# A decoder layer on one core: mixer and experts in one program and one SBUF tensor

**Profiler page.** How to read it: one execution, slowest core, us unless ns; L and a number is a source line. 1 busy time by engine, 2 the same in 40 slices (tenths; PEclk the granted TensorE clock), 3 DMA queues, 4 the chain that set the end, 5 groups by cost and what they waited for, 6 DMA issues and landing times. The chain is left out here.

```text
span 970.7 us, 10906 instructions
## 1 busy us (share of the span) xinstructions
PE 834.2 (86%) x4591; PEld 529.0 (54%) x4591; DVE 335.7 (35%) x570; ACT 170.4 (18%) x304; POOL 107.2 (11%) x134
## 2 busy tenths in 40 slices
PE   4999999999989888989999762799887977856996
PEld 3877888788878775667844242333332323323442
DVE  4126666597014332353311245111101110114444
ACT  3214320000023300230011110011101001123244
POOL 0001364100200123100000001011101000000000
PEclk9999999999989998899999975799989889977998
DMA  9221222223410020226300099999999999973001
GB/s 264 60 79 31 66 67 85 66 60 112 118 45 3 11 57 23 47 68 228 102 0 1 0 365 425 416 420 419 420 420 420 420 420 422 392 278 98 0 28 65
DMA packets 71070, 170.37 MB, mean 176 GB/s; under 512 B 7978, under 2 KB 48246, under 8 KB 58597
## 3 DMA queue, kind: packets, MB, share of 16 engines
q1 hardware_dynamic: 64973, 155.90, 42.6%
q0 software_dynamic: 6048, 13.77, 4.6%
HBM read 157.56 MB, written 20.13 MB: 183 GB/s over the span
## 5 line engine op out<-in xcount | busy, mean ns | idle before, releaser
L908 PE MATMUL PB<-hT,ring 128*128 128x272 f32 x1088 | 259.4, 401 | 0.4 <-DVE hT L636 0.4
L908 PEld LDWEIGHTS PB<-hT,ring 128*128 128x128 f32 x1088 | 210.7, 194 | 45.6 <-DVE hT L636 0.5
L1752 PE MATMUL PB<-wexp,BIG 128*64 128x512 f32 x352 | 86.3, 647 | 20.6 <-issue 18.3
L1638 DVE TENSOR_TENSOR BIG<-BIG,PB 128x256 f32<-128x256 f32 x16 | 6.7, 421 | 197.7 <-ACT BIG L1460 197.7
L1752 PEld LDWEIGHTS PB<-wexp,BIG 128*64 128x64 f32 x352 | 29.2, 148 | 70.0 <-issue 69.7
L908 PE MATMUL PB<-pooled,ring 128*128 128x272 f32 x256 | 60.2, 393 | 0.9 <-DVE pooled L823 0.9
L1869 PE MATMUL PQ<-wexp,mhT 128*128 128x512 f32 x128 | 57.5, 610 | 0.0
L1150 PE MATMUL PQ<-ARBK,merged 128*128 128x512 f32 x128 | 55.2, 593 | 1.6 <-DVE merged L830 1.6
L908 PEld LDWEIGHTS PB<-pooled,ring 128*128 128x128 f32 x256 | 48.6, 190 | 11.2 <-DVE pooled L823 1.3
L1752 PE MATMUL PB<-BIG 128*64 128x512 f32 x160 | 40.0, 658 | 9.8 <-issue 9.8
L1150 PEld LDWEIGHTS PQ<-ARBK,merged 128*128 128x128 f32 x128 | 24.3, 190 | 32.2 <-issue 30.1
(11 more groups left out here) (364 smaller groups left out, 950.1 us busy)
## 6 DMA issues: line engine op xcount, KB each, us to landing
wexp<-in_expert_gate SPq DMA_DIRECT2D x11, 2048.0 KB, 25.2
wexp<-in_expert_up SPq DMA_DIRECT2D x11, 2048.0 KB, 32.2
wexp<-in_expert_down SPq DMA_DIRECT2D x11, 2048.0 KB, 33.8
ring<-in_w_in SPq DMA_DIRECT2D x34, 512.0 KB, 4.2
BIG<-in_expert_gate SPq DMA_DIRECT2D x5, 2048.0 KB, 31.8
BIG<-in_expert_up SPq DMA_DIRECT2D x5, 2048.0 KB, 36.5
BIG<-in_expert_down SPq DMA_DIRECT2D x5, 2048.0 KB, 37.1
BIG<-in_x_prompt SPq DMA_DIRECT2D x8, 512.0 KB, 11.5
```

Of the source, the lines that this page charges most:

```text
L908: last = pe.matmul(PB[n % 2][:, h, 0:HT], w, x[:, h * HT:(h + 1) * HT], start=(k == 0), stop=(k == len(ops) - 1))
L1638: v.tensor_tensor(sg[b % 2], sg[b % 2], bank[2][:, 0:DE], ALU.mult).then_inc(S["silu_ready"], 1)
L1752: last = pe.matmul(bank[2][64 * e:64 * e + 64, :].rearrange("p (q f) -> p q f", q=2), xgT[x][:, k, 64 * e:64 * e + 64], gu, start=(k == 0) ...
```

**Timings so far.**

| | before |
|---|---|
| time, median of 3 runs | 977.17 us (972.62 to 979.46) |
| the profiled execution | 972.55 us, span 970.7 us |
| TensorE (matmul) busy | 834.2 us, 86% |
| VectorE busy | 335.7 us, 35% |
| ScalarE busy | 170.4 us, 18% |
| GpSimd busy | 107.2 us, 11% |
| DMA | 170.37 MB, mean 176 GB/s |
| granted TensorE clock, mean | 0.927 of full speed |

**Task.**

```python
def decoder_layer(x, p, pool_past, shift_past, wkv_past, pos0, lp):
    h = rmsnorm(x, lp['norm_mix'])
    proj = h @ lp['w_in']
    ...                                   # pooling branch y_a, RWKV-7 branch y_b, gates
    merged = (sigmoid(gate_a) * (y_a @ lp['w_branch_a'])
              + sigmoid(gate_b) * (y_b @ lp['w_branch_b']))
    x = x + merged @ lp['w_out']          # output projection
    h = rmsnorm(x, lp['norm_ffn'])
    x = x + hier_moe(h, ...)              # top-1 of 4 groups, top-2 of its 8 experts per token
    h = rmsnorm(x, lp['norm_ple'])
    ple = sigmoid(h @ lp['w_ple_gate']) * (p @ lp['w_ple_proj'])
    return x + ple                        # followed by a last rmsnorm

def hier_moe(h, ...):
    ...
    for e in range(32):
        hid = silu(h @ e_gate[e]) * (h @ e_up[e])
        y = y + comb[:, e:e + 1] * (hid @ e_down[e])
```

**Change tried.** Both parts now hand back one function for each engine, and a single block calls the mixer's and then the experts' on each engine; what ordered them at the boundary is now semaphores (`x_normed`, `router_inputs_loaded`, and others). All large tensors are views of one SBUF tensor, `arena`. Slots 0 and 1 lie over mixer buffers that are free when the merge is done, and are loaded then. Slot 2 lies at `C_AT`, where the routing tensors are too, so its first load waits for the routing and the first gather. The residual stays at `X_AT` in place of the trip to `xd`. The embedding inputs lie in slot 1 and are loaded one block sooner, the embedding gate weights in slot 2 one block later. The gathered rows, hidden tensors and outputs of a pair have room of their own. Many semaphores of the mixer's sample part and of the experts' overflow loop are merged into counters, with the same waits.

```diff
+SLOT = 12288
+BIG_AT = SLOT + 1408
+X_AT = BIG_AT + 5 * 4 * T
+M_AT = X_AT + NTILE * D
+SMALL_AT = BIG_AT + 8 * 4 * T
+MERGED_AT = SMALL_AT + 7552
+WO_AT = MERGED_AT + KD * T
+C_AT = M_AT + 9728
+HN_AT = M_AT
+HT2_AT = HN_AT + NTILE * D
+NARENA = C_AT + SLOT
+class Arena:
+    def __init__(self, whole):
+        self.whole = whole
+    def at(self, off, shape):
+        n = math.prod(shape[1:])
+        x = self.whole[0:shape[0], off:off + n]
+        if len(shape) == 3:
+            return x.rearrange("p (a b) -> p a b", a=shape[1])
+        return x
...
@@ mixer, sync @@
-        small = load_for_experts(sp, a, kept, router_inputs_loaded)
-        sp.wait_ge(router_inputs_loaded, small)
-        sp.wait_ge(outputs_stored, counts["out"])
+        load_for_experts(sp, a, kept, router_inputs_loaded)
+        sp.wait_ge(outputs_stored, 16 * N_OUT)
         sp.wait_ge(states_stored, 32)
+        sp.wait_ge(merged_ready, KD)
...
@@ mixer, vector, norm_tile @@
-            v.tensor_scalar(HN[0:r, n, :], x0[0:r, n, :], ss[0:r, n:n + 1], None, ALU.mult)
+            v.tensor_scalar(HN[0:r, n, :], x0[0:r, n, :], ss[0:r, n:n + 1], None, ALU.mult).then_inc(x_normed, 1)
...
@@ experts @@
-    slots = [wexp[:, 0:SLOT], wexp[:, SLOT:2 * SLOT], BIG[:, 0:SLOT]]
+    slots = [arena.at(0, [P, SLOT]), arena.at(SLOT, [P, SLOT]), arena.at(C_AT, [P, SLOT])]
...
+    routing = arena.room(C_AT, C_AT + SLOT)
+    LT = routing([36, T])
+    row_hot = routing([P, 10, P])
+    rt = routing([P, 2860])
...
@@ experts, sync @@
-        for n in range(NTILE):
-            for i in range(2):
-                sp.dma_start(hd[i * T + n * P:i * T + n * P + ROWS[n], :], HN[0:ROWS[n], n, :]).then_inc(S["x_stored"], 16)
-        for n in range(NTILE):
-            sp.dma_start(tile_rows(xd, n), X1[0:ROWS[n], n, :]).then_inc(S["residual_parked"], 16)
         for b in range(2):
             load_gate_up(sp, b, b, gate_up_loaded[b])
             load_down(sp, b, b, down_loaded[b])
-        sp.wait_ge(S["x_stored"], 16 * NCHOICE)
-        sp.wait_ge(S["residual_parked"], 16 * NTILE)
-        sp.wait_ge(S["x_turned"], 2 * NTILE)
+        for n in range(NTILE):
+            sp.wait_ge(x_normed, NTILE + n + 1)
+            for i in range(2):
+                sp.dma_start(hd[i * T + n * P:i * T + n * P + ROWS[n], :], HN[0:ROWS[n], n, :]).then_inc(S["x_stored"], 16)
+        sp.wait_ge(S["table_ready"], 1)
+        sp.wait_ge(S["plan_ready"], 1)
+        sp.wait_ge(rows_gathered[0], 16)
         load_gate_up(sp, 2, 2, gate_up_loaded[2])
         load_down(sp, 2, 2, down_loaded[2])
...
         sp.wait_ge(S["block_ready"], E_PAIRS - 2)
-        sp.dma_start(WG, a["w_ple_gate"][0].rearrange("(p k) m -> p k m", k=KD)).then_inc(S["gate_weights_loaded"], 16)
-        sp.wait_ge(S["block_ready"], E_PAIRS - 1)
         for n in range(NTILE):
             src = a["p_prompt"][0, 0, n * P:(n + 1) * P, :] if n < 4 else a["p_sample"][0].rearrange("b t d -> (b t) d")
             sp.dma_start(pin[0:ROWS[n], n, :], src).then_inc(S["embeddings_loaded"], 16)
         sp.dma_start(wproj, a["w_ple_proj"][0].rearrange("(k p) m -> p k m", p=P)).then_inc(S["embeddings_loaded"], 16)
-        for n in range(NTILE):
-            sp.dma_start(X2[0:ROWS[n], n, :], tile_rows(xd, n)).then_inc(S["residual_fetched"], 16)
         sp.dma_start(gf, a["norm_final"].partition_broadcast(P)).then_inc(S["final_gain_loaded"], 16)
+        sp.wait_ge(S["block_ready"], E_PAIRS - 1)
+        sp.dma_start(WG, a["w_ple_gate"][0].rearrange("(p k) m -> p k m", k=KD)).then_inc(S["gate_weights_loaded"], 16)
...
@@ experts, tensor @@
+        pe.wait_ge(router_inputs_loaded, 16 * 7)
         for g in range(2 * NTILE):
             n, q = g // 2, g % 2
             r = ROWS[n]
+            pe.wait_ge(x_normed, NTILE + n + 1)
...
@@ program @@
-        with nc.cleanup_on_exit():
-            with ExitStack() as half:
-                mixer(nc, a, o, half, BIG[:, :], PB, PQ, bank, kept)
-        with ExitStack() as half:
-            experts(nc, a, o, half, BIG[:, :], bank, kept)
+        mix = mixer(nc, a, o, arena, PB, PQ, bank, kept, shared)
+        moe = experts(nc, a, o, ctx, arena, bank, kept, shared)
+        block = ctx.enter_context(nc.Block())
+
+        @block.sync
+        def _(sp):
+            mix[0](sp)
+            moe[0](sp)
...
```

More of the change, by code:

```diff
@@ L81, in two_halves, with room, take, mixer @@
     return bank[4][NSM * q:NSM * q + NSM, :]
-def mixer(nc, a, o, ctx, BIG, PB, PQ, bank, kept):
-    def sb(name, shape, dt=F32):
-        return ctx.enter_context(nc.sbuf_tensor(name, shape, dt))
+SLOT = 12288
[18 more added lines that the diff above has]
+        return x
+    def room(self, off, end):
+        place = [off]
+        def take(shape):
+            x = self.at(place[0], shape)
+            place[0] += math.prod(shape[1:])
+            assert place[0] <= end, (place[0], end)
+            return x
+        return take
+def mixer(nc, a, o, arena, PB, PQ, bank, kept, shared):
     def sem(name):
@@ L92, in mixer @@
     W8 = 4 * T
+    BIG = arena.at(BIG_AT, [P, 8 * W8])
+    front, side, back = arena.room(0, SLOT), arena.room(SLOT, BIG_AT), arena.room(SMALL_AT, MERGED_AT)
     slot = lambda i, n=W8: BIG[:, i * W8:i * W8 + n]
@@ L97, in mixer @@
     CW = C * 128 + 64
-    ARBK = sb("ARBK", [P, 2 * J * CW])
+    ARBK = arena.at(WO_AT, [P, 2 * J * CW])
     AR = ARBK[:, 0:J * CW].rearrange("p (j x) -> p j x", j=J)
     BK = ARBK[:, J * CW:2 * J * CW].rearrange("p (j x) -> p j x", j=J)
-    hT = sb("hT", [P, KD, T])
+    hT = front([P, KD, T])
     NU = 5
[L103 to L113, removed]
+    ring = front([P, NU, KD * P])
+    merged = arena.at(MERGED_AT, [P, KD, T])
+    zx = side([P, 2, T + 1])
+    dz = back([P, T])
+    twa = back([P, T])
+    sgd = back([P, T])
+    sga = back([P, 2, T])
+    ux = back([P, 15 + T])
+    uxs = back([P, NB, 19])
+    pt = back([P, 2, 15 + NPR + NB * 19])
+    pooled = back([P, J, T])
     mixw = merged[:, 7, 0:512].rearrange("p (g d) -> p g d", g=J)
-    cst = sb("cst", [P, NCONST])
+    cst = front([P, NCONST])
     w2z = merged[:, 5, 0:512]
     a2z = merged[:, 6, 0:512]
[L118 to L123, removed]
+    g2w = front([P, 512])
+    rows = front([46, P])
+    vec = side([P, 46])
+    omka = side([P, J])
+    gmix = front([P, KD])
+    ss = shared["ss"]
     sh_in = merged[0:NB, 0:4, :].rearrange("p a b -> p (a b)")[:, 0:ZB * P]
-    stT = sb("stT", [P, ZB, NB])
-    sh = sb("sh", [P, 9, ZB])
-    shT = sb("shT", [9 * ZB, P])
+    stT = front([P, ZB, NB])
+    sh = front([P, 9, ZB])
+    shT = front([9 * ZB, P])
     pl_in = merged[0:120, 4, 0:512]
[L129 to L132, removed]
+    plT = front([P, J, 120])
+    ul = side([P, J, 47])
+    ulT = back([47, 512])
+    GL = back([P, J, C + NB])
     c_ = lambda name: cst[:, CONST[name][0]:CONST[name][0] + CONST[name][1]]
@@ L209, in mixer @@
             last_use[unit_of(kind, i)] = n
+    squares_summed, mean_square_ready, root_ready = (shared[n] for n in ("squares_summed", "mean_square_ready", "root_ready"))
+    x_normed, x_turned, x_turned_taken, router_inputs_loaded = (shared[n] for n in ("x_normed", "x_turned", "x_turned_taken", "router_inputs_loaded"))
+    small_turned, small_taken = sem("small_turned"), sem("small_taken")
     consts_loaded = sem("consts_loaded"); identity_loaded = sem("identity_loaded"); table_warm = sem("table_warm"); vectors_loaded = sem("vectors_loaded"); x_loaded = [sem(f"x_loaded{n}") for n in range(NTILE)]
@@ L245, in mixer @@
     zpos = {i: n for n, i in enumerate(zorder)}
-    counts = {}
+    N_OUT = 1 + 2 + 1 + NB
     def took(eng, n):
@@ L276, in mixer @@
     x0 = BIG[:, 5 * W8:5 * W8 + NTILE * D].rearrange("p (n d) -> p n d", n=NTILE)
[L277 to L281, removed]
+    (w_out_loaded, residual_loaded, x1_ready, states_stored, output_squares_ready, sample_states_loaded, merged_ready,
+     sample_pe_done, sample_act_done, sample_dve_done, sample_pool_done) = [
+        sem(n) for n in ("w_out_loaded residual_loaded x1_ready states_stored output_squares_ready sample_states_loaded merged_ready "
+                         "sample_pe_done sample_act_done sample_dve_done sample_pool_done").split()]
+    HN = arena.at(HN_AT, [P, NTILE, D])
     WT_N = 1 + NB
@@ L285, in mixer, with sync @@
     rate_used, key_factor_ready = sem("rate_used"), sem("key_factor_ready")
[L286 to L291, removed]
+    def sync(sp):
         sp.dma_start(cst[:, 0:P], a["consts"][:, 0:P]).then_inc(identity_loaded, 16)
@@ L432, in _ @@
                                         ARs[:, j, x, :].rearrange("p (b t) -> p b t", b=NB))
-        last.then_inc(sample_ar_spread, 1)
+        last.then_inc(sample_pool_done, 1)
         pool.wait_ge(state_ready, C + 1)
@@ L449, in _, with scalar @@
         pool.dma_start(o["wkv_sample"][0].rearrange("b h v k -> v b h k"), WOUT.rearrange("v b (h k) -> v b h k", h=H)).then_inc(states_stored, 16)
-    @block.scalar
-    def _(act):
```

(152 more changed lines are left out.)

317 lines of the change are left out of this document (142 added, 175 removed).

**Estimate beforehand.** It took a bubble at the block boundary and, after routing, weight transfers as the bounds. Gains of 4 to 5 us in start and stream and 8 in the tail made about 12.5: 977 to 964.5 us, 8 in 10 between 953 and 973.

**Effect.** New time over old: 0.9947, so faster.

| | before | after |
|---|---|---|
| time, median of 18 runs each | 976.66 us | 970.67 us |
| ratio, 95% interval | | 0.9947 (0.9924 to 0.9969) |
| span of the profiled execution | 970.7 us | 966.8 us |
| moved by DMA | 170.37 MB | 165.91 MB |
| granted TensorE clock, mean | 0.927 | 0.926 |

The kernel became about 0.5% faster: 6 us between the medians, 5 us between the means. The forecast was 12.5 us. The 4.46 MB that are moved less are the residual's trip to DRAM and back (544 rows of 4 KB, stored once and loaded once).

The account below looks back on a forecast made before the run.

Parts of the forecast that it names:

- The stream: Expert weight transfers after routing: 14 pairs at 16.5 us, last gate and up product near 828 to 830 us, 4 to 5 gained.
- the boundary: Between mixer and experts: without the block boundary, the experts' first transposes are taken about 2.5 us sooner.
- the gather: First gather after routing: should land in about 3 us on empty queues, near 601 us, against 8.44 amid weight traffic.
- The forecast's reason: Third slot holds the routing data, so its load and all after wait for the first gather: 4 to 5 us gained.
- The tail: Embedding stage: weights load one block sooner, the 13.76 us wait overlaps the last block's products, about 5 remain: 8 us gained.

**Why the forecast was half wrong.**

The forecast was 964.5 us, from two gains: 4 to 5 us in the start and the weight stream, 8 us in the tail. Measured were 970.67 us.

**The stream: right in mechanism and nearly in size.** The prediction said that two preloaded pairs, about 33 us of transfers, would bring only 4 to 5 us, because the third slot's load has to wait for routing and the first gather, and that the last gate and up product would start at 828 to 830 us. It started at 830.14, against 833.85. Its terms: the boundary was sized at 2.5 us, and VectorE took the first transposes 2.15 us sooner, of which 1.1 were left at the end of routing (598.72 against 599.84 us); the gather was put at 3 us on empty queues, a figure with no row behind it, and took 4.30, against 8.44 amid weight traffic. The first gate and up product so started 5.3 us sooner (607.39 against 612.73), the last one 3.7. But 1.7 of the 3.7 us went again within that last product: it ran at a granted clock of 0.81 and took 8.79 us, where the same product had 1.00 and took 7.09 before.

The forecast's reason, that the third slot shares its room with the routing data, was only part of it. With the routing data moved away and all three slots full before routing ends, the kernel took 969.39 us (0.9933 of before, where the change has 0.9947), and the stream ended 1.9 us sooner relative to routing. The fourth pair has no slot until the first gate and up product is done, at about 617 us, so whatever is loaded earlier only moves the time in which the queues stand idle. Nor was loading during the output projection worth anything that shows: with the two loads issued 67.5 us later, behind the projection, the kernel took 968.75 us (0.9963, interval 0.9931 to 0.9994), and the stream's length was unchanged (231.6 against 231.4 us). The kernel before had used the routing time for the same loads, with its queues full; the price was a slow first gather. By the traces that price is the larger part of what the change took away: when the gather was made to share the queues again, 2.0 of the 2.6 us gained between the end of routing and the last gate and up product were lost, though the times of the two kernels lie too close to show it.

**The tail: this step failed.** The step put ScalarE's wait for a scatter, which stands right behind the last block, at nothing. The prediction said that the 13.76 us wait for the embedding weights would be overlapped by the last block, "of which about 5 us remain in its place: 8 us gained". The weights did land in time, and TensorE made its first embedding transposes at 848.7 us. But then ScalarE, which has to take them, stood until 858.5 us in that wait, for the last scatter of the even-numbered pairs, and TensorE behind it. This is why the tail started at 858.89 us and not near 850. The wait is in both kernels, ahead of a loop over extra blocks, and it is unconditional. In the kernel before it was hidden: the scatter was issued at 846.35 us and landed 9.1 us later, at about 855.5, while the chain's embedding wait ended at 860.77. After the change it took another 0.9 us from the landing until TensorE went on (857.97 to 858.89). So taking away the first wait alone could gain some 4.4 us there and not 8 (an estimate from these times: 860.77 less 855.5 and 0.9). The changed kernel issued the scatter 2.0 us sooner, but it took 13.6 us in place of 9.1, and 4.4 + 2.0 - 4.5 = 1.9 us is what was measured. The 2.0 us come from the earlier end of the last block; the tail itself gave nothing. Two experiments show it, each by one edit. With ScalarE's wait moved into the loop's branch the kernel took 960.32 us, ratio to before 0.9854 against the change's 0.9947, some 9 us; the forecast was a ratio of 0.987, so with this one wait gone the kernel gains what was forecast, and a little more. With the wait kept and the 4 MB of gate weights issued behind the scatter, it took 959.62 us (0.9841): that scatter then landed in 3.8 us in place of 13.6.

The change itself had a hand in it. It moved the gate weights one block later, to 842.39 us, 2 us ahead of the scatter that ScalarE waits for; before, the scatter had shared the queues with other loads of the tail and landed in 9.1 us. The Trainium skill, "DMA: Bandwidth & Descriptors", section "Queues, rings and completion order", says that each DMA engine takes turns between the queues it has work for, a packet at a time. By that a small transfer beside a large one would be slowed and not starved, and the trace agrees in direction (3.8 us with no weight load beside it, 13.6 beside 4 MB); what share each queue got was not measured.

**The main cause of the measured outcome.** Only about 0.5% was gained because the larger gain that the change had prepared, an embedding stage ready at 849 us, was given back: ScalarE stood 9.8 us in its wait for a scatter that the gate weights slowed. Both kernels that remove this wait, one by the branch and one by the order of the loads, stand at 0.9854 and 0.9841 of before in place of 0.9947, 9 to 10 us less. What was gained came, by the traces, from the experts' start some 5 us sooner: a first gather on queues without weight traffic (4.30 against 8.44 us) and the boundary, and not from weights loaded during the projection. Of these 5 us 2.0 were left at the end of the last gate and up product (838.93 against 840.94). That this start made the 0.5% is read from the traces; no run shows it by its time.

What stays open: the median gained 6 us and the profiled execution's span 3.9, of which 1.9 stand at the embedding products, 2.5 at the first gate products (891.24 against 893.73), and 1.4 more came within these, which took 14.22 us in place of 15.65. How much of the rest is the clock that the expert and gate products happened to be granted was not separated: the 18 runs of the changed kernel alone go from 967.08 us at a mean clock of 0.930 to 976.61 at 0.919. Nor did a run put back the residual's trip through DRAM alone.

**What to carry to other kernels.**

Before a wait on the chain is counted as gained, look for the waits that end just ahead of it on the other engines of the same stage: the gain is the distance to the next one, here some 4.4 us of a 13.76 us wait, and less if the change makes that next one longer. Transfers brought forward gain only what the buffers behind them can take up; in a ring, ask when the first slot is freed, not when the first load can start. And when a load is moved, ask which small transfer it will now stand beside, and who waits for that one.

**What the runs showed of the hardware that was not expected.**

- A scatter by index landed in 3.8 us with no weight load beside it, in 9.1 us beside the loads of the tail before the change, and in 13.6 us beside one load of 4 MB; the first gather likewise in 4.3 us without weight loads and in 8.4 to 9.0 us amid them.
- The same 32 matmuls at the same place of the schedule took 7.09 us at a granted clock of 1.00, 8.79 us at a mean of 0.81, and 10.09 us at a mean of 0.70 (the kernel that loads the third slot without waiting for the gather). TensorE had stood idle for 2.04, 2.39 and 3.74 us just ahead of them; what set the clock was not separated. After the change this made 2.0 us of earlier end out of 3.7 us of earlier start.
